# RG-LRU stage: the bf16 conversion of the convolved blocks 1 to 7 on ScalarE instead of VectorE

**Profiler page.** How to read it: one execution, slowest core, us unless ns; L and a number is a source line. 1 busy time by engine, 2 the same in 40 slices (tenths; PEclk the granted TensorE clock), 3 DMA queues, 4 the chain that set the end, 5 groups by cost and what they waited for, 6 DMA issues and landing times.

```text
span 1239.9 us, 20069 instructions; the slowest of 8 cores (1209.5 to 1239.9 us)
## 1 busy us (share of the span) xinstructions
PE 960.5 (77%) x6661; PEld 464.2 (37%) x6661; DVE 862.3 (70%) x1363; ACT 830.4 (67%) x1104; POOL 93.4 (8%) x111
## 2 busy tenths in 40 slices
PE   0349988786787976888888869977687888877696
PEld 0334434343343533444444434532233333332243
DVE  2444758887788643445363567665899999987997
ACT  4568759897696852554746644556798988899043
POOL 0100010101002041012000100010000000000000
PEclk9999988898897997999998979998799999999798
DMA  9970030404004049859220887752210220023958
GB/s 286 237 171 2 13 35 6 43 2 48 1 1 46 1 102 124 106 99 104 57 44 1 169 192 285 237 130 21 22 18 5 22 22 5 1 35 48 351 195 305
DMA packets 113284, 111.28 MB, mean 90 GB/s; under 512 B 69216, under 2 KB 90912, under 8 KB 112672
## 3 DMA queue, kind: packets, MB, share of 16 engines
q0 software_dynamic: 79392, 28.84, 21.7%
q1 hardware_dynamic: 33792, 81.16, 20.2%
HBM read 114.68 MB, written 24.15 MB: 112 GB/s over the span
## 4 chain that ended last, share of the span: by engine, by line
PE 44%; ACT 15%; DVE 14%; DMA 12%; issue 11%; POOL 2%; SPq 1%; DVEq 0%; ACTq 0%; POOLq 0%
PE psum L648 12%; PE psum L949 9%; PE psum L840 8%; DVE phase L1388 6%; DMA persist<-w_in_e 5%; DVE phase L1380 4%; DMA phase<-w_mod 3%; PE psum L989 3%; DMA phase<-xall 2%; ACT phase L1346 2%; PE psum L998 2%; PE psum L700 1%; ACT phase L1342 1%; PE psum L911 1%; DMA persist<-w_out_o 1%
## 5 line engine op out<-in xcount | busy, mean ns | idle before, releaser
L648 PE MATMUL psum<-persist 128*128 128x512 bf16 x1280 | 318.9, 400 | 78.7 <-ACT phase L1329 25.7
L648 PEld LDWEIGHTS psum<-persist 128*128 128x128 bf16 x1280 | 124.9, 101 | 250.8 <-issue 130.4
L1380 DVE TENSOR_TENSOR phase<-psum,phase 128x512 f32<-128x512 f32 (+4 forms) x200 | 135.4, 696 | 119.3 <-ACT phase L1256 58.1
L840 PE MATMUL psum<-persist 128*128 128x512 bf16 x608 | 150.8, 397 | 15.6 <-ACT phase L1205 5.7
L949 PE MATMUL psum<-phase,persist 128*128 128x512 bf16 x640 | 145.2, 386 | 2.4 <-DVE phase L1380 2.3
L1388 DVE SCALAR_TENSOR_TENSOR phase<-psum,persist,phase 128x256 bf16<-128x256 f32 (+5 forms) x151 | 122.5, 846 | 14.8 <-PE psum L648 7.2
L1045 ACT ACTIVATE phase<-phase 128x1024 bf16<-128x1024 f32 x60 | 63.2, 1054 | 86.3 <-DVE phase L1380 77.1
L1238 ACT ACTIVATE phase<-phase 128x768 bf16<-128x768 f32 (+1 forms) x64 | 50.2, 789 | 100.7 <-DVE phase L1380 96.7
L1388 DVE SCALAR_TENSOR_TENSOR phase<-phase 128x512 bf16<-128x512 f32 (+3 forms) x84 | 97.2, 1184 | 28.1 <-ACT phase L1321 17.5
L1380 DVE TENSOR_TENSOR phase<-phase 128x256 bf16<-128x256 bf16 (+10 forms) x162 | 95.5, 620 | 20.4 <-ACT phase L1346 16.1
L949 PEld LDWEIGHTS psum<-phase,persist 128*128 128x128 bf16 x640 | 62.5, 99 | 76.8 <-issue 8.7
(11 more groups left out here) (153 smaller groups left out, 1425.7 us busy)
## 6 DMA issues: line engine op xcount, KB each, us to landing
phase<-xall SPq DMA_DIRECT2D x20, 1024.0 KB, 13.0
xres<-phase SPq DMA_DIRECT2D x10, 1024.0 KB, 8.4
phase<-xres SPq DMA_DIRECT2D x10, 1024.0 KB, 13.5
y_all<-phase SPq DMA_DIRECT2D x10, 1024.0 KB, 8.8
phase<-w_mod SPq DMA_DIRECT2D x8, 1024.0 KB, 16.8
persist<-w_in_e POOLq DMA_DIRECT2D x32, 256.0 KB, 10.7
persist<-w_mod POOLq DMA_DIRECT2D x11, 512.0 KB, 13.4
phase<-pm SPq DMA_DIRECT2D x4, 1280.0 KB, 7.7
```

Source lines behind the costliest of these rows:

```text
L648: ins = pe.matmul(out, lhsT=w[:, k, c0:c0 + n], rhs=rhs_of(k), start=k == 0, stop=k == 7)
L840: ins = pe.matmul(bk, lhsT=w[:, k, c0:c0 + 128], rhs=hT_all[:, k, t0:t0 + 512], start=k == 0, stop=k == 7)
L1380: return dve.tensor_tensor(out=out, in0=in0, in1=in1, op=op)
```

**Old kernel.**

| | us |
|---|---|
| median of 3 runs (lowest, highest) | 1242.62 (1239.59, 1248.71) |
| profiled execution, its own time | 1241.52 |
| its span on the slowest core (core 6) | 1239.9 |
| spans of the 8 cores | 1209.5 to 1239.9 |
| median of die 0, of die 1 | 1228.2, 1226.3 |
| busy in the whole span: TensorE, VectorE, ScalarE | 960.5 (77%), 862.3 (70%), 830.4 (67%) |

**Reference program.**

```python
xb, g = jnp.split(h @ w_in, 2, axis=-1)
xc = centred_dwconv(xb, conv_w, conv_b).astype(jnp.float32)
...
for d in range(2):
    gates = jnp.einsum('bthi,ghij->gbthj', xblk, gate_w[d])...      # 8 blocks of 128 channels
    r = jax.nn.sigmoid(gates[0]); i = jax.nn.sigmoid(gates[1])
    log_a = -RG_C * r * jax.nn.softplus(-lam[d])
    a = jnp.exp(log_a)
    u = jnp.sqrt(-jnp.expm1(2.0 * log_a)) * (i * xc)
    hs, h_fin = linear_recurrence(a, u, s0[:, d])
...
y = ((outs[0] + outs[1]) * jax.nn.silu(g)).astype(h.dtype)
```

**Change tried.** ScalarE now converts blocks 1 to 7: in its program `cast(c + 1)` stands behind `decay(c)`, whose last operation is the second square root, and in front of `silu(c, 0)`. Each conversion is two activations with the function Copy, 512 columns and then 2048. VectorE keeps the conversion of block 0 alone. Semaphores follow the move.

```diff
+    def rg_cast(c):
+        return sg["rg_xcb" if c == 0 else "rg_xcb_act"]
...
             def gates(c, d, i):
-                q.wait_ge(*sg["rg_xcb"].at((c, 1 if i == 4 else (0, 0) if c == 0 and i < 2 else 0)))
+                q.wait_ge(*rg_cast(c).at((c, 1 if i == 4 else (0, 0) if c == 0 and i < 2 else 0)))
...
+            def cast(c):
+                for s_, cols in ((1, slice(2048, 2560)), (0, slice(0, 2048))):
+                    q.wait_ge(*sg["rg_xc"].at((c, s_)))
+                    q.wait_ge(*sg["rg_gtmm"].at((c - 1, 1, 4, 1)))
+                    act.activation(out=L.xcb[:, cols], in_=L.xc[c % 2][:, cols], func=AF.Copy).then_inc(*rg_cast(c).up((c, s_)))
...
                 if c + 1 < 8:
                     tap(c + 1)
                 decay(c)
+                if c + 1 < 8:
+                    cast(c + 1)
...
                     for j in (0, 1, 3):
                         short(j)
-                    cast(c + 1, 0)
                     long(0)
...
                     long(3)
-                    cast(c + 1, 1)
                     if c >= 1:
                         y(c - 1, 2)
```

More of the change, by code:

```diff
@@ L1297, in tap @@
                         q.wait_ge(*sg["rg_v"].at((c - 2, 1)))
-                        q.wait_ge(*sg["rg_xcb"].at((c - 2, s_)))
+                        q.wait_ge(*rg_cast(c - 2).at((c - 2, s_)))
                     act.activation(out=xc[:, cols], in_=psum[:, cols] if s_ == 0 else rg_short(c), func=AF.Identity, scale=cw[:, 2, c:c + 1],
@@ L1828, in cast @@
                 q.wait_ge(*sg["rg_xc"].at((c, s_)))
-                if c >= 1:
-                    q.wait_ge(*sg["rg_gtmm"].at((c - 1, 1, 4, 1)))
                 dve.tensor_copy(out=L.xcb[:, cols], in_=L.xc[c % 2][:, cols]).then_inc(*sg["rg_xcb"].up((c, s_)))
@@ L2187, in out @@
                 q.wait_ge(*sg["rg_v"].at((7, 1)))
-                q.wait_ge(*sg["rg_xcb"].at((7, 0)))
+                q.wait_ge(*rg_cast(7).at((7, 0)))
                 load(0)
```

**Forecast.** The prediction took a loop through ScalarE and TensorE to bound this stage: 1242.6 us before, plus 17.5 us for seven ScalarE conversions and 1 us for low clock, gave 1261 us, range 1253 to 1269.

**Effect.** Change in run time: +1.7%.

The changed kernel takes 1267.22 us (median of 4 runs, 1261.34 to 1268.29), the kernel before 1244.66 us beside it (1239.59 to 1248.71): a ratio of 1.0169, 95% interval 1.0124 to 1.0215, so slower by 1.2 to 2.2%. By the ratio that is 21.0 us, with an interval of 15.4 to 26.8 us. The profiled execution took 1268.16 us with a span of 1266.5 us on its slowest core, core 4. In some executions one die shows a lower granted clock and the time is up to 7% longer; the medians and ratios of the experiments leave these out.

A forecast was written before the change was run, and what follows sets the result against it.

The forecast's parts named there:

- ScalarE and TensorE form the loop, and VectorE is not in it: In this stage ScalarE and TensorE set the pace; VectorE waits for ScalarE, so relieving it returns almost nothing.
- The conversion costs 2.5 us a block, 17.5 us for seven: ScalarE's casts between second square root and silu table load cost 2.5 us per block, 17.5 us for seven blocks.
- The low clock adds 1 us, 5 at most: Longer TensorE pauses slow the first matmuls behind them in more blocks, about 1.3 us each; 1 us counted, up to 5.
- The pause: TensorE's wait for the first silu eviction in each block grows from 2.24 to almost 5 us.
- The sum: Whole kernel: 1242.6 + 17.5 + 1 = 1261 us, range 1253 to 1269.
- The strongest rival: VectorE limits the loop; its 1.7 us per block return seven times, ScalarE's casts fill waits: 1233 us; no separate chance given.

**Why the prediction was right on the time, and too small in one term.**

The main cause of the slowdown is that ScalarE's conversion stands in the chain that sets the pace, in front of the silu eviction that frees TensorE's banks. It costs 2.3 us per block directly, and the change costs about half of that again through TensorE's clock. The kernel became slower by a ratio of 1.0169 (1.0124 to 1.0215), 21 us; the forecast was 1261 us with a range of 1253 to 1269 us, and 1267.22 us was measured. Of the 6 us between them 2 are the kernel before, which took 1244.66 us beside it and not 1242.6. Below, the stage is the time on a core from the first to the eighth and last load of ScalarE's table for silu, median of eight cores: 267.7 us before and 289.3 us after. "With the clock held" means that matmuls whose results nothing reads were put into TensorE's pause ahead of the silu eviction, behind which its granted clock then stayed at 1.00; in the first block it succeeded in the changed kernel, but not on most cores of the two others in which it was done.

- **ScalarE and TensorE form the loop, and VectorE is not in it: right.** The forecast read this from a ScalarE without gaps and a VectorE that waited 1.39 us for a root. With VectorE's conversions put back beside ScalarE's, the stage took 289.65 us against 289.3 us. With the conversion left out altogether and TensorE's clock held, the distance from block to block was 38.5 us, the same as in the kernel before with the clock held. The forecast took three of the 15 conversions in its row for block 0; the trace has one of block 0 there and two on another line, so 11.6 of the 12.0 us left VectorE. Nothing hangs on it.
- **The conversion costs 2.5 us a block, 17.5 us for seven: right, a little high.** It took 2.41 us for its two activations, and the stretch from the start of the roots to the silu table load grew by 2.3 us, since an activation begins shortly before the one ahead of it has ended. With the clock held, the distance between blocks was 40.80 us against 38.49 us, 2.31 us more, so seven conversions are 16.2 us. From the Trainium skill, "ScalarE: Activation LUTs", section "What ACT_TABLE_LOAD costs": an activation with immediate scale and bias takes 186 ns plus 0.833 ns per element, and two in a row overlap by about 93 ns. An estimate from it is 0.61 + 1.89 - 0.09 = 2.41 us, and the trace agrees with it. The same page of the Trainium skill, section "Table sets: the hidden batching unit", says that cheap functions such as copy are in every table set. The trace agrees, as there is no table load between root and conversion.
- **The low clock adds 1 us, 5 at most: this term was mis-sized, with 7.9 us in its place.** The forecast took 1.3 us for a block whose first matmuls after the pause ran slow, took that for some blocks only, and expected a pause of almost 5 us. In the changed kernel all eight cores had all six of the later pauses followed by slow matmuls (eight took 3.4 to 3.6 us instead of 1.89), where the kernel before had 17 of 48. Filling the pause with matmuls took 12.3 us off the changed kernel's stage (289.3 to 277.0 us), on average 1.9 us a block (42.7 to 40.8 us). The kernel before had 4.4 us of the same kind already: 267.7 us less the 263.3 us that six distances of 38.49 us and a last one of 32.36 us make. So the change added 12.3 - 4.4 = 7.9 us through the clock, an estimate, since the 263.3 us are added up. The kernel before with its pause filled took 265.5 us; its first distance was up to 2.2 us too long, because the fill ran at low clock there and past the eviction. On the one core with no conversion where the clock held in the first block too, the stage was 263.4 us. The Trainium skill, "TensorE: Matmul & The Clock Gate", part 1 on the clock gate, puts it that the throttled state is the default and activity releases it. The granted clock of 0.50 in the later part of the pause, and of 1.00 over the same stretch once it was filled, agree.
- **The pause: 5.89 us, not almost 5.** The forecast added ScalarE's time to the 2.24 us of TensorE's pause and overlooked that VectorE's relief works here too. VectorE hands over its last `y` (the product of the sums with silu(g), read from a bank that g needs) earlier, TensorE ends its part of g earlier, and waits longer for the same eviction: 5.89 us, against 4.56 us with VectorE's conversions put back. The time is the same in both, so this cost nothing more here; the clock was low after every pause already.
- **The sum.** For the stage, 16.2 us of conversion and 7.9 us of clock make 24.1 us; 23.9 us was measured (21.6 us between the first and the last silu table load, and 2.3 us in front of it). The clock's share is itself a difference of stage times, so what this tests is the conversion: with the clock held the stages differ by 277.0 - 263.3 = 13.7 us, and six conversions at 2.31 us are 13.9 us. The forecast of 17.5 and 1 made 18.5 us. The whole kernel's 21 us has an interval of 15.4 to 26.8 us, which holds both. The clock term was 7 us too small, and the conversion's 1.3 us too large; the range of 8 us to each side covered this, though the forecast had allowed for only 4 us of the clock's 7 by its "up to 5 us".
- **The strongest rival, VectorE as the true limit with 1233 us: not so.** It would need VectorE's 1.7 us per block to come back, and nothing of it did. (Seven times 1.7 us off 1242.6 us is 1230.7 us, not 1233.) With no conversion on either engine (the gate matmuls of blocks 1 to 7 then read block 0's values) the stage was not shorter but longer, 276.5 us against 267.7 us, and with TensorE's pause filled there it was 264.9 us, beside 265.5 us for the kernel before with its pause filled.

That the place counts is shown by one more run: with ScalarE's conversion between its second and third silu eviction, the stage took 277.95 us instead of 289.3 us, 1.5 us more than with no conversion at all, but still 10.2 us more than before. The conversion hides there behind matmuls at low clock. In the one block of two cores where the clock held, it cost 2.05 us (34.42 us instead of 32.37 us), as the gate matmuls then waited 1.45 us for it. So it is not shown that this place is cheap at full clock. Not tried: that place with the pause filled, and whether a fill makes the whole kernel faster.

**What to carry to other kernels.**

Before work goes to another engine, find the loop that sets the pace, and see whether the new place is in front of an operation that another engine waits for; here the same ScalarE work two evictions later took 11.3 us less of the stage, though it was hidden by slow matmuls and cost 2.05 us in a block where they ran at full clock. Work taken off an engine that has slack gives nothing back, and may lengthen another engine's pause by finishing its inputs earlier. Where TensorE pauses in every block, look at the granted clock behind the pause and count that as a term of its own.

**What the runs showed of the hardware that was not expected.**

Taking 1.66 us of work per block (1.23 and 0.43 us) away from VectorE in the kernel before, and adding nothing, made the stage longer by 8.8 us. TensorE's pause grew from 2.24 to 3.58 us, and the first eight matmuls behind it took more than 1.89 us after 44 of 48 pauses instead of 17 of 48. In the changed kernel 24 matmuls that compute nothing of use, put into each pause of 5.89 us (44 into the first, longer one), shortened the stage by 12.3 us.
